# Encoder trunk: the Fourier weight's transform put into the Fourier stage, and the second layer's norm and logits woven into its last product

### What is the reference?

```python
def fourier_mixer(h, w_f):                      # layer 1
    hg = h.reshape(b, s, 4, 256)
    f = jnp.fft.fft2(hg, axes=(1, 3), norm='ortho').real
    return f.reshape(b, s, d) @ w_f

for l in range(2):
    h = rmsnorm(x, norm_mix[l])
    x = x + (diff_ssd_mixer(h, ...) if l == 0 else fourier_mixer(h, w_fourier[0]))
    h = rmsnorm(x, norm_ffn[l])
    x = x + hier_moe(h, router_group_w[l], ..., expert_w1[l], expert_w3[l], expert_w2[l])
```

### What was edited?

1. `norm_transpose` and `route` of layer 0 do nothing for the Fourier weight any more, and the DRAM tensor `fourier_rows` is gone. The Fourier stage loads the raw weight group by group, transforms it in 16 half units of one PSUM bank each (banks 6 and 7), and ScalarE writes the high and low parts straight into the SBUF tensor of the products. TensorE does eight half units ahead of the token transform and eight between its cosine steps; the sines of the first two groups wait until all 16 are done.
2. Layer 1 has no norm stage. Squares, norm, transposes, the copy of the transposed tile and the logits of its eight tiles stand between the nine products, tile order 0, 1, 5, 2, 6, 3, 7, 4. The products use banks 0 to 3 alone (before: 0 to 7), the transposes 4 and 5, the logits 6. The logits come out by token, with the transposed tile as the stationary side. The normed tiles go to `h_rows` from a buffer of two, and the stage waits for the stores.
3. Layer 1's first expert weights are loaded in its route stage.

Fourier stage, TensorE:

```diff
+                def weight_dft(i):
+                    u, half = i // 2, i % 2
+                    gr, d = u // 2, u % 2
+                    pe.wait_ge(wfl[gr % 2], 64 * (gr // 2 + 1))
+                    wait(pe, flr, i - 1)
+                    for k in range(2):
+                        last = nc.tensor.matmul(g.ps[:, 6 + half, :], ch[:, d, k, :], wf[:, gr % 2, k, half * HALF:(half + 1) * HALF], start=k == 0, stop=k == 1)
+                    last.then_inc(fm, 1)
+                def weight_rest(i):
+                    u, half = i // 2, i % 2
+                    pe.wait_ge(fhr, i + 1)
+                    nc.tensor.matmul(g.ps[:, 6 + half, :], nident[:], w[:, u % 2, 0, u // 2, half * HALF:(half + 1) * HALF], start=False, stop=True,
+                                     skip_group_check=True).then_inc(fsub, 1)
+                def weights(first, end):
+                    for i in range(first, end):
+                        weight_dft(i)
+                        if i > first:
+                            weight_rest(i - 1)
+                    weight_rest(end - 1)
...
+                pe.wait_ge(cr, 4)
+                weights(0, 8)
                 pe.wait_ge(tl, 48)
...
+                cosines(0)
+                weights(8, 11)
+                cosines(1)
+                weights(11, 14)
+                cosines(2)
+                weights(14, 16)
+                pe.wait_ge(flr, 16)
+                pe.wait_ge(fo, 6)
+                for a in range(3):
+                    for gr in range(2):
+                        sines(gr, 6 + gr, a)
+                cosines(3)
...
+                def transposes(n):
+                    pe.wait_ge(hr2, n + 1)
+                    wait(pe, te2, n)
+                    hv = hb[:, n % 2, :].rearrange("p (q j) -> p j q", j=KT)
+                    for j in range(KT):
+                        last = nc.tensor.transpose(g.ps[:, 4 + j // 4, (j % 4) * P:(j % 4 + 1) * P], hv[:, j, :], g.ident[:])
+                    last.then_inc(tr2, 1)
+                def logits(n):
+                    pe.wait_ge(te2, n + 1)
+                    c = LAST[n] * LOGITS
+                    for j in range(KT):
+                        last = nc.tensor.matmul(g.ps[:, 6, c:c + LOGITS], hT2(n)[:, j, :], rw[:, j, :], start=j == 0, stop=j == KT - 1)
+                    last.then_inc(lg2, 1)
...
+                x_part(0)
...
+                y_part(0)
+                x_part(1)
+                transposes(0)
+                y_part(1)
+                logits(0)
+                x_part(2)
+                transposes(1)
+                y_part(2)
+                logits(1)
+                transposes(2)
+                x_part(3)
+                logits(2)
+                transposes(3)
+                y_part(3)
+                logits(3)
+                transposes(4)
+                pe.wait_ge(zw, 4)
+                pe.wait_ge(xa, 4)
                 product(0, vt, 0, cols(0), True).then_inc(xr, 1)
+                logits(4)
+                transposes(5)
+                logits(5)
+                transposes(6)
+                logits(6)
+                transposes(7)
+                logits(7)
```

ScalarE (weight_part copies half a unit from its bank into `w`) and VectorE:

```diff
+                def weights(first, end, of):
+                    for i in range(first, end):
+                        weight_part(fm, fhr, 0, i)
+                        if i > of[0]:
+                            weight_part(fsub, flr, 1, i - 1)
+                    if end == of[1]:
+                        weight_part(fsub, flr, 1, end - 1)
...
+                weights(0, 2, (0, 8))
+                squares(0)
+                weights(2, 6, (0, 8))
+                edges(0)
+                weights(6, 8, (0, 8))
+                squares(1)
+                weights(8, 11, (8, 11))
+                edges(1)
+                squares(2)
...
+                def normed(n):
+                    dve.wait_ge(rr2, n + 1)
+                    wait(dve, tr2, n - 1)
+                    wait(dve, hst[n % 2], 16 * (n // 2))
+                    V.scalar_tensor_tensor(out=hb[:, n % 2, :], in0=g.x[:, LAST[n], :], scalar=r2[:, n:n + 1], in1=gb2[:], op0=ALU.mult, op1=ALU.mult).then_inc(hr2, 1)
...
+                add_y(0)
+                add_x(1)
+                normed(0)
+                add_y(1)
+                add_x(2)
+                normed(1)
+                normed(2)
+                add_y(2)
+                add_x(3)
+                normed(3)
+                normed(4)
+                add_y(3)
                 dve.wait_ge(ya, 4)
                 dve.wait_ge(xr, 5)
                 tt(V, g.x[:, 4, :], g.x[:, 4, :], halves(0), ALU.add).then_inc(xa, 1)
+                normed(5)
+                normed(6)
+                normed(7)
```

More of the change, by code:

```diff
@@ L150, in _ @@
                 if weights is not None:
[L151 to L156, removed]
+                    load_first(sp, weights)
                 if stored is not None:
@@ L1181, in _, with route @@
                     add(t)
-def route(nc, g, layer, fw=None):
+def route(nc, g, layer, weights=None):
     io = g.io
@@ L1228, in _ @@
                 sp.dma_start(rb[:, GROUPS:], io["router_expert_b"][layer].rearrange("g e -> (g e)").partition_broadcast(P)).then_inc(rl, 16)
[L1229 to L1237, removed]
+                if layer == 0:
+                    sp.wait_ge(g.h_stored, 16 * T)
+                if weights is not None:
+                    load_first(sp, weights)
             @block.tensor
             def _(pe):
[L1241 to L1265, removed]
                 pe.wait_ge(ch, 1)
@@ L1429, in load_w2, with load_first @@
     sp.dma_start(e.w2s[:, s, :, :].rearrange("p j n -> p (j n)"), e.w2[bass.ds(expert, 1), :, :].rearrange("e p n -> (e p) n")).then_inc(e.w2l[s], 16)
+def load_first(sp, e):
+    for s in range(2):
+        for n in range(2):
+            load_w13(sp, e, n, s, s)
+    load_w2(sp, e, 0, 0)
 def experts(nc, g, layer, e):
@@ L1545, in _ @@
                 pool.wait_ge(x0, 1)
-                pool.wait_ge(g.h_stored[layer], 16 * T)
+                if layer == 0:
+                    pool.wait_ge(g.h_stored, 16 * T)
                 gather_x(0, 0, 0)
@@ L1744, in _, with combine_fourier @@
                     sp.wait_ge(out, 16 * T)
[L1747 to L1788, removed]
+def combine_fourier(nc, g):
     io = g.io
@@ L1826, in combine_fourier @@
         gt = [g.sem(f"y_by_token_loaded{s}_mix1") for s in range(BUF)]
-        gl, tl, wl, wsl = g.sem("gain_loaded_mix1"), g.sem("dft_tokens_loaded"), g.sem("w_fourier_dft_loaded"), g.sem("w_fourier_128_loaded")
+        gl, tl = g.sem("gain_loaded_mix1"), g.sem("dft_tokens_loaded")
+        wsl, cl, wfl = g.sem("w_fourier_128_loaded"), g.sem("dft_channels_loaded"), [g.sem(f"w_fourier_loaded{n}") for n in range(2)]
+        cr, fm, fhr, fsub, flr = (g.sem(f"fourier_w_{n}") for n in ("channels_ready", "ready", "hi_ready", "reduced", "lo_ready"))
         ds, ad, sq, rr = g.sem("dve_fourier_step"), g.sem("combined_mix1"), g.sem("sumsq_ready_mix1"), g.sem("rstd_ready_mix1")
@@ L1834, in combine_fourier @@
         xr, yr, xa, ya, zw = g.sem("x_part_ready"), g.sem("y_part_ready"), g.sem("x_part_added"), g.sem("y_part_added"), g.sem("mirror0_written")
+        gl2, rl2 = g.sem("gain_loaded_ffn1"), g.sem("router_loaded_ffn1")
+        sq2, rs2, rr2, hr2 = g.sem("sumsq_ready_ffn1"), g.sem("rstd_step_ffn1"), g.sem("rstd_ready_ffn1"), g.sem("h_ready_ffn1")
+        hst = [g.sem(f"h_stored{n}_ffn1") for n in range(2)]
+        tr2, te2, lg2 = g.sem("h_transposed_ffn1"), g.sem("hT_ready_ffn1"), g.sem("logits_ready_ffn1")
         yv = g.y_rows.rearrange("(t p k) n -> t p k n", p=P, k=2)
@@ L1842, in _, with load_y, load_w @@
             def _(sp):
-                for n, t in enumerate(tiles[:BUF]):
-                    sp.dma_start(yg[:, n, :, :], yv[t]).then_inc(gt[n], 16)
-                    if n == 0:
-                        sp.dma_start(gb[:], io["norm_mix"][1].partition_broadcast(P)).then_inc(gl, 16)
+                def load_y(n):
+                    wait(sp, ad, n - BUF + 1)
+                    sp.dma_start(yg[:, n % BUF, :, :], yv[tiles[n]]).then_inc(gt[n % BUF], 16)
+                def load_w(gr):
+                    wait(sp, fm, 4 * (gr - 1))
+                    b, done = wf[:, gr % 2], wfl[gr % 2]
+                    sp.dma_start(b[:, 0, :], io["w_fourier_direct"][gr]).then_inc(done, 16)
+                    sp.dma_start(b[0:1, 1, :], io["w_fourier_128"][gr:gr + 1, :]).then_inc(done, 16)
+                    sp.dma_start(b[1:16, 1, :], io["w_fourier_mirror"][gr][1:16, :]).then_inc(done, 16)
+                    sp.dma_start(b[16:P, 1, :], io["w_fourier_mirror"][gr][16:P, :]).then_inc(done, 16)
+                dch = io["c_dft_channels"]
+                load_y(0)
+                load_y(1)
+                for dst, src in ((chr_[:], dch[0:P, :]), (ch[:, 0, 0, :], dch[0:P, 0:P]), (ch[0:1, 0, 1, :], dch[P:P + 1, 0:P]),
```

(185 more changed lines are left out.)

121 lines of the change are left out of this document (41 added, 80 removed).

### What did one profiled run look like?

One profiled execution on the slowest core, in us unless ns is written; L12 is line 12 of the kernel. 1 busy time (PEld: TensorE's weight loads), 2 busy tenths in 40 slices (PEclk: granted clock), 3 DMA queues, 4 the chain that ended last, 5 costly groups with the idle time before them and its releaser, 6 DMA issues. The chain is left out here.

```text
span 1888.8 us, 22003 instructions
## 1 busy us (share of the span) xinstructions
PE 1532.9 (81%) x7021; PEld 1156.9 (61%) x7021; DVE 1072.8 (57%) x1519; ACT 740.9 (39%) x1183; POOL 479.0 (25%) x480
## 2 busy tenths in 40 slices
PE   6996873888888876987499999982995399999980
PEld 4795643777777764864277667650573276767650
DVE  4635993464646464135177777755544577677644
ACT  4333322262626263022255555531203155555530
POOL 2004772112121200010224344331001234434430
PEclk8997785898999997999699999995998599999995
DMA  5100002010100004046479999956305279999956
GB/s 182 47 1 1 1 0 66 1 35 1 34 0 23 1 10 170 1 171 239 162 283 356 365 359 350 360 216 263 154 1 215 89 290 365 355 360 367 353 193 272
DMA packets 87611, 316.87 MB, mean 168 GB/s; under 512 B 23105, under 2 KB 41195, under 8 KB 60408
## 3 DMA queue, kind: packets, MB, share of 16 engines
q1 hardware_dynamic: 67097, 274.04, 38.2%
q0 software_dynamic: 19296, 33.60, 4.7%
q10 hardware_dynamic: 1152, 8.39, 1.1%
HBM read 298.13 MB, written 54.53 MB: 187 GB/s over the span
## 5 line engine op out<-in xcount | busy, mean ns | idle before, releaser
L88 DVE TENSOR_TENSOR w_lo_e<-w_raw,w_hi_e 128x2048 fp32r<-128x2048 f32 x128 | 292.5, 2295 | 129.2 <-ACT w_hi_e L1630 129.2
L1630 ACT ACTIVATE w_hi_e<-w_raw 128x2048 fp32r<-128x2048 f32 x128 | 243.9, 1917 | 80.4 <-DMA w_raw<-in_expert_w 53.9
L1593 PE MATMUL ps<-w,hiddenT_e 128*128 128x512 f32 x512 | 233.5, 599 | 9.7 <-DVE hiddenT_e L1678 9.7
L1612 PE MATMUL ps<-w_hi_e,xT_hi_e 128*128 128x512 f32 x512 | 206.6, 404 | 0.0
L1612 PE MATMUL ps<-w_hi_e,xT_lo_e 128*128 128x512 f32 x512 | 201.1, 393 | 0.0
L1612 PE MATMUL ps<-w_lo_e,xT_hi_e 128*128 128x512 f32 x512 | 200.9, 392 | 0.0
L1593 PEld LDWEIGHTS ps<-w,hiddenT_e 128*128 128x128 f32 x512 | 97.9, 192 | 108.9 <-issue 104.1
L1540 POOL DMA_INDIRECT y_rows<-y_block_e,scatter_rows_e x64 | 65.0, 1016 | 348.8 <-DVE y_block_e L1683 321.5
L88 DVE TENSOR_TENSOR xT_lo_e<-ps,xT_hi_e 128x512 fp32r<-128x512 f32 x132 | 85.1, 687 | 76.9 <-ACT xT_hi_e L1636 76.9
L1641 ACT ACTIVATE y_block_e<-ps 128x512 f32<-128x512 f32 x64 | 38.2, 598 | 195.4 <-PE ps L1593 195.4
L894 PE MATMUL ps<-w_qkv_hi,hT_mix_hi 128*128 128x384 f32 x256 | 90.2, 352 | 26.6 <-DVE w_qkv_lo L88 25.2
(11 more groups left out here) (324 smaller groups left out, 3104.1 us busy)
## 6 DMA issues: line engine op xcount, KB each, us to landing
w_raw<-in_expert_w SPq DMA_DIRECT2D x128, 1024.0 KB, 13.5
w<-in_expert_w SPq DMA_DIRECT2D x64, 1024.0 KB, 8.9
h_rows<-h_ffn SPq DMA_DIRECT2D x16, 512.0 KB, 15.0
y_by_token_mix<-y_rows SPq DMA_DIRECT2D x8, 1024.0 KB, 12.5
w_fourier_dft<-fourier_rows SPq DMA_DIRECT2D x4, 2048.0 KB, 23.8
y_by_token<-y_rows ACTq DMA_DIRECT2D x8, 1024.0 KB, 11.1
w_ssd_raw<-in_w_in SPq DMA_DIRECT2D x5, 1024.0 KB, 5.7
w_qkv_raw<-in_w_in SPq DMA_DIRECT2D x9, 512.0 KB, 4.0
```

Of the source, the lines that this page charges most:

```text
L88: return e.tensor_tensor(out=out, in0=a, in1=b, op=op)
L1593: last = nc.tensor.matmul(g.ps[:, 5 + half, :], hT[:, j, :], w2s[:, s, j, half * HALF:(half + 1) * HALF], start=j == 0, stop=j == 1)
L1612: last = nc.tensor.matmul(g.ps[:, s, :], a[:, s, j, :], b[:, s, :, j, :], start=j == 0 and n == 0, stop=j == KT - 1 and n == 2)
L1630: nc.scalar.activation(wh[:, s, n, :, :], raw[:, s, n, :, :], ACT.Copy).then_inc(whr, 1)
```

### How fast was the old version?

| what | value |
|---|---|
| time, median of 3 (lowest to highest) | 1880.63 us (1880.1 to 1886.36) |
| profiled execution: its own time, its span | 1890.62 us, 1888.8 us |
| busy: TensorE, VectorE, ScalarE, GpSimd | 81%, 57%, 39%, 25% |
| Fourier stage, 1310 to 1314 us: TensorE busy | 0.00 us |
| 1314 to 1319 us: TensorE busy, granted clock | 4.76 us, 0.50 |
| 1329 to 1334 us, 1334 to 1350 us: granted clock | 0.75, 1.00 |
| 1365 to 1385 us (products): TensorE busy | 20.00 us |
| layer 1's norm stage, the eight transposes of one tile, TensorE | 1.16 us |

### What was expected?

The prediction took TensorE, idle in the Fourier stage only until 1314.2, to pay for the moved transform. Route -26, Fourier stage +40 and layer 1's norm 0 summed to +14 us: 1894 us, range 1874 to 1910.

### What happened to the run time?

Run time went up by 1.7%.

The changed kernel took 1913.15 us (median of 4 runs, 1908.96 to 1923.76), against 1881.72 us before (1880.1 to 1886.36 over 4 runs). The ratio is 1.0172, with a 95% interval of 1.0125 to 1.0218: slower by 31 us. The profiled execution after took 1915.49 us, the one before 1890.62 us, so the two traces stand 25 us apart, and it is these 25 us that they can explain; the interval of the ratio goes from 24 to 41 us.

What follows compares the result with a forecast made beforehand.

Steps and rivals of the forecast that it cites:

- The third: Layer 1's norm woven into the products: nine products, transposes, logits, waits and tail sum to 90 us as before, 0 us change.
- the second: Fourier stage: the weight's transform in 16 half units makes the products start some 40 us later.
- Layer 0's route gives back 26 us: Layer 0's route stage: the transform, which ended last there, leaves it, so the stage gets 26 us shorter.
- The mechanism given: Fourier stage: a half unit has half the matmuls but still waits for two 0.6 us copies, estimated 3.0 us.
- VectorE's chain would slip but stay hidden: Fourier stage: VectorE's chain runs later too, but is hidden, with no time added for it.
- The transform was put at 54 us: Fourier stage: four half units at half clock and twelve at full clock make 54 us, with bubbles at group ends.
- the head start and an earlier full clock: Fourier stage: some 11 us of idle TensorE found, with the earlier clock 14 to 18 us taken off.
- The idle time of TensorE ahead of three groups of transposes: Layer 1's woven products: transposes wait three times for adds of 2.35 us and the norm, some 10 us.
- The products were all taken at 5.7 us: Layer 1: the nine products stay at 5.7 us each, 52 us.
- the tail behind the last product: Layer 1: add, norm, a store that frees the buffer, norm, transposes, copy and logits follow, about 13 us.
- The strongest way to the other side: ScalarE's copies hide behind TensorE and the woven norm stalls less, each 15 us or so: 1862 us; chance of faster 0.13.

### Why was the prediction right in its direction and too low in its size?

The prediction said 1894 us, slower by 14, with a range up to 1910; the kernel took 1913.15 us. It added up three terms, of -26, +40 and 0 us. The third failed, above all in the time behind the last product; the second came out because two errors in it cancelled.

- **Layer 0's route gives back 26 us. Right.** From the stage's first instruction to the experts' first split weight the kernel before needed 59.9 us and the kernel after 33.8 us.
- **The Fourier stage's products start 40 us later. The sum came out, at 39.4 us, in part by luck.** This is the main cause of the slowdown: the transform of the weight, which cost only 26 us in the route stage because five of its eight units ran there beside VectorE's long chain (the chain ended at 898.1 us, the transform's last copy at 917.0), costs 39 us in the Fourier stage, where TensorE was already busy from its first matmul to the end. With this move alone the kernel took 1898.41 us against 1883.76, and the stage 109.9 us instead of 72.1 to its first product. The mechanism given was right: a half unit took 3.22 us (estimated 3.0), and TensorE waits 1.03 us for ScalarE's copies in each. With the low part of the weight left out, half units took 2.0 us and the stretch was 14.3 us shorter; the other 25 us are the transform's own matmuls, by addition and not by a run. That VectorE's chain would slip but stay hidden held as well. Two sizes were off. The transform was put at 54 us and its bubbles, with four half units at the low clock; it took 49.5 us with all waits, as the clock was at 1.00 from 1282 us on, behind the matmuls of the first two half units. And 14 to 18 us were taken off for the head start and an earlier full clock; the head start gave 10.3 us and the earlier clock nothing: the token transform took 48.9 us by itself where it had taken 48.7, because the clock fell back to 0.50 in it. Each error is about 5 us, one to either side. Net of the 26.1 us that the route stage gave back, the move costs 13.3 us.
- **The woven norm gains nothing and costs nothing: 90 us before and after. Wrong, it costs 10.3 us**, from 90.8 to 101.1 us, and this is the second cause. With the weave alone the kernel took 1899.13 us against 1886.06. The parts of that term can be checked one by one. The idle time of TensorE ahead of three groups of transposes was put at 10 us and measured 9.2. The products were all taken at 5.7 us; the products with the sines behind the idle times took 6.6 to 7.3 us, because the granted clock fell to 0.60, 0.66 and 0.72 there, about 4 us in all, and that was not in the sum. To the end of the last product the forecast's parts make 76 us, and 78.5 were measured, so little was lost up to there. With the transposes put between the two halves of these products the idle times shrank to two of 0.90 us, the clock held at 1.00 and the stretch fell to 89.6 us. The step that failed most is the tail behind the last product: put at 13 us, as one pass through add, norm, a store that frees a buffer, norm, transposes, copy and logits, it took 22.6 us. VectorE did wait for that store, but only 1.6 us, and that did not set the time. What ended last was TensorE's own row of transposes, wait for ScalarE's copy and logits, three times 6.5 us, most of it at the low clock. With a second pair of PSUM banks for one of these tiles the three waits closed, the clock held, the tail took 12.4 us with the wait for the store still in it, and the stretch fell by 10.1 us to 91.0. The two repairs, transposes inside a product and the second pair of banks, were not run together.

So what was missing in the sum is mostly one thing: idle times of 1 to 4 us were priced at their own length, not with the halved clock behind them (about 4 us in the products and 7 us in the tail); the other part is three waits for ScalarE in the tail, 3.3 us. The strongest way to the other side, ScalarE's copies hiding behind TensorE and a weave that stalls less, did not happen in the change as made; two times 15 us off 1894 would also be 1864, where the prediction says 1862. The Trainium skill's page "TensorE: Matmul & The Clock Gate", section "HAM oscillation — how this bites in real kernels", tells of a kernel whose bursts each start at the low clock because waits stand between them. These traces agree in kind, with the clock at 0.50 to 0.53 behind waits of 0.87 and 1.11 us in the tail, but there the waits are longer and for DMA, and here they are for VectorE and ScalarE.

The remaining difference of 6 us between the traces (25 us) and the medians (31 us) is within the spread of single executions, 1875.7 to 1894.3 us for the kernel before over all runs of it. Part of this spread lies ahead of the changed stages: in the five traces with the transform moved, which have the same code up to there, layer 0's route began anywhere from 851.12 to 861.43 us. Why was not pursued.

### What carries over to other kernels?

Before work is moved out of a stage, look at which engine is idle where it lands: a stage whose engine is busy from its first matmul to its last takes nearly the whole price, and a pipeline of two buffers pays its hand-off once per piece, so halving the pieces doubles the hand-offs (1.11 us for each 5.28 became 1.03 for each 3.22). When small work is woven between large matmuls, put it where its input is already there or nearly so, in the middle of the next product rather than ahead of it: here that was worth 11.5 us for three moved groups. And an idle time of TensorE is to be priced with the slower matmuls behind it; a row of transpose, copy, multiply with one buffer is the worst place, since it can run at the low clock to its end.

### What did the runs show of the hardware that was not expected?

- Two waits of TensorE that add to 2 us can decide the clock of the next 17. In the tail of the kernel after, idle times of 0.87 and 1.11 us were followed by a granted clock of 0.50 to 0.53 until the stage ended; with the transposes of one tile sent to a second pair of banks only the first of them was left, the clock stayed at 0.97 to 1.00, and the same instructions took a little over half as long.
- A busy TensorE can lose its clock, too. The transform's half units ahead of the token transform ran at 1.00 from 1282 us on, in spite of a wait of 1.03 us in each 3.22, but in the window from 1304 to 1308 us, wholly busy with matmuls that have a contraction of one row, the clock fell to 0.58, and from 1308 to 1316, busy all the time with these, with matmuls of one column and from 1313.91 on with full ones of 512 columns, it was 0.50:

```profile
1284.00:1287.00 3.00, 1.97 (x6) 0.65 (x4) 0.01 (x1) 2.74 (x6) 0.93 (x2) 1.00 0.99 378
1304.00:1308.00 4.00, 4.00 (x7) 1.51 (x6) 1.22 (x2) 1.68 (x4) 0.90 (x2) 0.58 0.88 273
1308.00:1312.00 4.00, 4.00 (x14) 2.69 (x12) 3.97 (x5) 0.00 (x0) 0.00 (x0) 0.50 0.05 18
1312.00:1316.00 4.00, 4.00 (x13) 2.97 (x14) 3.96 (x5) 0.00 (x0) 0.00 (x0) 0.50 0.00 0
```

  The kernel before has the same matmuls at 0.50 from its first at 1314.23, there behind 35 us of idle time, to 1328 us. In the kernel after the clock fell once more in a stretch without idle time, to 0.50 from 1346 to 1348 us, which made eight matmuls of the token transform take 5.38 us instead of 3.68. That it is their shape and not what came before them was not tried.
